# Interleaving retention and memory tiles, with all memory gates made in the projection, in a two-layer hybrid decoder step

## The chip, the core and the metric

One program runs on one core of a Trainium2 chip. The metric is the device time of one execution in microseconds, the median of several runs. The engines are named as in the profile: PE is TensorE's matmul, PEld its weight load, DVE is VectorE, ACT is ScalarE, POOL is GpSimd, SP is SyncE. All arithmetic is float32. What a measurement of this kernel can tell from no change is about 0.2%.

## The reference, cut to what matters

Two layers, each a mixing block and a routed expert block, run over 512 prompt positions (four tiles of 128) and 64 decode positions (8 sequences of 8, one tile of 64 rows). The mixing block projects the tokens once to 3340 columns and splits them among four groups of 4 heads of 64. The change touches groups B, C and the cached part of D:

```python
# B, retention (chunks of 128; r is the state)
s = einsum('bhld,bhmd->bhlm', qc, kc) * decay
o = einsum('bhlm,bhmd->bhld', s, vc) + einsum('bhld,bhde->bhle', qc, r) * q_dec
r = c_dec * r + einsum('bhld,bhle->bhde', kc * k_dec, vc)
# C, mLSTM memory (c, n, m are the state)
b = cumsum(lfc, -1);  a = b + m[..., None]
dmat = where(causal, b[..., :, None] - b[..., None, :] + ic[..., None, :], -inf)
m_t = maximum(a, max(dmat, -1))
w_in = exp(dmat - m_t[..., None]);  w_st = exp(a - m_t)
s = einsum('bhld,bhmd->bhlm', qc, kc) * w_in
num = einsum('bhlm,bhmd->bhld', s, vc) + w_st[..., None] * einsum('bhld,bhde->bhle', qc, c)
den = sum(s, -1) + w_st * einsum('bhld,bhd->bhl', qc, n)
h = num / maximum(abs(den), exp(-m_t))[..., None]
# D for the decode rows: 8 new queries of each sequence against 2048 cached keys and values
lp = einsum('bqhd,bkhd->bhqk', q, k_past) * scale + cn[..., :, None] + suffix[..., None, :]
p = softmax(concatenate([lp, ln], -1), -1)
```

The decode rows of B and C start from a state per sequence, the prompt rows from zero; every state is an output.

## The kernel before, in words

Each layer runs its stages one after the other: the projection (PE products L2064 to L2092, DVE `take_product` L1261), B (retention), C (memory), D (attention), the output projection, and the experts. Beside B, C and D, the cached attention of the 8 decode sequences is threaded into the same instruction streams by hand: each engine has a function `cache_step(u)` (PE L2225, ACT L986, DVE L1512), and `cache_steps(n)` calls put the next n of 72 steps at chosen places. Step u turns four 128x128 key blocks on PE (L2235) into PSUM bank 0, ACT copies them out, and PE multiplies them with the queries one step later (L2198). Eight steps make one sequence; its softmax runs in the eight steps behind (turning the scores L2208, the maxima L2250 and L2256, then the values, L2217 to L2222). POOL gathers each sequence's keys in two halves of 1 MB (`gather_keys`, L877) and values of 2 MB (L873); there is one buffer for keys and one for values, so a half is fetched when PE has turned the half before it (signal e_kps), four steps before it is needed.

B's loop (PE L2281, DVE L1550, ACT L1009) goes over five tiles, one at a time: PE turns q and k (`turn_qk`, L2008), ACT copies them, PE makes the scores (L2142), DVE weights them (`sw`), PE multiplies with the values and the state (`mixed`, L2157), updates the state (L2301), and DVE adds up output and state. The next tile's `turn_qk` waits for the state of the tile before (b_state). Three cached steps lie in a tile (B_STEPS, L445). Only one tile's set of buffers (qkT, sw, kd, vx) exists.

C's loop (PE L2309, DVE L1586, ACT L1024) is the same with five cached steps a tile, plus the gates: for every tile a diagonal matrix is broadcast by PE (L2320), DVE scans it for the running maximum (L1599), ACT makes the weights by exp, a last row is broadcast (L2331), and two small exps follow (ACT L1044 on). The decode tile of B and C (t == NP) spreads queries and keys over sequences by masks (`sample_queries` L1486, `sample_keys` L1496, PE `sample_update` L2176) and has 16 products of the states (L2173).

`keep_busy` (PE L1976) multiplies constant tables into an unused bank, 512 columns at a time; 18 such fillers (36 instructions) run in B and C of a layer, among them one in each sequence's step g == 4 (L2254).

The order on SP (L749 to L772): after the projection it loads 24 pieces of decode state and reloads the tokens x (five tiles), then waits for B's end and stores 8 pieces of retention state, then for C's end and stores 16 pieces of memory state, of which 8 have 4-byte elements.

Of the kernel before, what the change touches and what calls it, by code (L numbers as in the profile page):

```python
# [14 lines left out]
P = 128  # L15
# [86 lines left out]
def summed(pair, name):  # L102
# [9 lines left out]
    "s_in": 384, "rs_out": 128, "cs_out": 256, "wout_in": 16, "ln_par": 64, "r_w": 112, "logf_gathered": 128,  # L112
    "k_gathered0": 128, "k_gathered1": 128, "v_gathered": 128, "tokens_sent": 160, "y_init": 5, "outputs_back0": 32,
    "outputs_back1": 32, "outputs_back2": 32, "outputs_back3": 32, "outputs_back4": 32, "xT_sb": 20, "gelu_done": 1,
    "norm_rs": 1, "stored": 240, "chain_a": 7, "f_exp": 1, "silu_done": 1, "e_Tsb": 5, "b_Tsb": 10, "e_ksb": 64,
    "sigm_done": 1, "e_rsb": 8, "e_p": 8, "c_Tsb": 10, "c_vx": 5, "c_w": 20, "c_exps": 5, "c_gs": 5, "d_Tsb": 8,
    "d_exp": 16, "d_pTsb": 16, "rms_r": 3, "o_low": 1, "o_rstd": 5, "r_exp": 3, "rows_moved": 2,
    "n_std": 5, "idx_set": 2, "chain_v": 315, "z_sb": N_UNITS[0], "norm_sum": 1, "ws_s8": 1, "va_ready": 1, "w_sums": SUMS[0],
    "f_in": 1, "ws_sb": 2, "f_gates": 1, "gate_sb": 1, "e_tot": 1, "e_cumsb": 1, "b_kd": 5, "b_sw": 5, "b_state": 5,
    "e_pm": 8, "e_dg": 8, "qm_q": 2, "qm_sb": 2, "e_xs": 8, "km_sb": 8, "e_lf": 8, "e_ym": 8, "c_free": 1, "c_dg": 5,  # L120
    "c_t": 5, "c_mt": 5, "c_gin": 5, "c_kd": 5, "c_sw": 5, "c_cd": 5, "d_dg": 4, "d_ncr": 4, "d_lgx": 16, "d_y": 4,
    "rms_s": 3, "merged": 3, "m_sb": 10, "y_free": 5, "o_var": 5, "ln_n": 5, "r_lg": 1, "r_e2": 1, "r_picked": 3,
    "planned": 2, "n_mean": 5, "n_done": 5, "xT_ps": 20, "z_ps": N_UNITS[0], "ws_ps": 2, "gate_ps": 1, "a_ps": 1, "d_cum": 1,
    "e_T": 1, "e_cumps": 1, "b_T": 5, "e_kps": 64, "b_sc": 5, "e_row": 64, "b_out": 5, "b_up": 4, "e_psum": 8,
    "e_s": 8, "e_mt": 8, "e_bc": 8, "qm_ps": 2, "km_used": 8, "e_pv": 8, "c_T": 5, "c_row": 5, "c_sc": 5, "c_last": 5,
    "c_out": 5, "c_up": 5, "d_T": 4, "d_row": 4, "d_lg": 16, "d_pT": 16, "d_o": 16, "m_ps": 10, "e_fin": 1, "o_ps": 5,
# [3 lines left out]
def make_tables():  # L130
# [29 lines left out]
    reset = np.zeros((P, HEADS, P))  # L160
    reset[:, :, 0] = RESET
    put("reset", reset)
# [6 lines left out]
    reset = np.zeros((NS, HEADS, NS))  # L169
    reset[:, :, ::DEC_SEQ] = RESET  # L170
    put("reset_s", reset)
    half = np.repeat(np.arange(2), HD)
    put("last_of", (j[:, None, None] == DEC_SEQ * (2 * np.arange(BP)[:, None] + half) + DEC_SEQ - 1))
    put("seq_of", (2 * np.arange(BP)[:, None] + half[:, None, None] == block))
# [10 lines left out]
    put("q_dec_s", np.exp(log_g * (step[:, None] + 1.0)))  # L185
# [3 lines left out]
    put("c_dec_s", np.tile(np.exp(log_g * DEC_SEQ), (P, 1)))  # L189
    put("start", np.where(i[:, None] == 0, 0.0, NEG))  # L190
# [53 lines left out]
def decoder(nc, d):  # L244

    ctx = ExitStack()
    with ctx:
# [34 lines left out]
        small = sb("small", [P, 600])  # L282
# [26 lines left out]
        def stat(w):  # L309

            cut[0] += w
            assert cut[0] <= 600, cut[0]
            return small[:, cut[0] - w:cut[0]]
# [13 lines left out]
        qkT = carve(r2, 512, 4, P)  # L327
        sw = carve(r2, 1024, HEADS, P)
        wexp = carve(r2, 1536, HEADS, P)
        mrow = carve(r2, 2048, HEADS, P)  # L330
        diag = carve(r2, 2560, HEADS, P)
        kd = carve(r2, 3072, GW)
        vx = carve(r2, 3328, HEADS, HD + 1)
        mix = carve(r2, 3588, HEADS, HD + 1)
        mrow_flat = mrow.rearrange("p a b -> p (a b)")
# [5 lines left out]
        rs = carve(xT, 0, BP, HEADS, HD)  # L341
        cs = carve(xT, 1024, BP, HEADS, HD + 1)
        qm = carve(xT, 2064, BP, HEADS, NS)
        km = carve(xT, 3088, DEC_BATCH, HD)
        qd2 = carve(xT, 3600, HEADS, 2 * HD)
# [98 lines left out]

        B_STEPS, C_STEPS, D_STEPS = (1, 1, 1), (1, 1, 2, 1), (1, 1)  # L445
        MT, BC, NEW = 0, P, 420
        CU = HEADS * (HD + 1)
        rows = [P] * NP + [NS]
        tiles = range(NT)

# [2207 lines left out]
```

## Time and profile before

| what | value |
|---|---|
| median of 3 runs | 1592.13 us (1591.2 to 1593.54) |
| span of the profiled execution (its own time is not listed apart from it) | 1596.3 us |
| PE busy | 1420.5 us, 89% of the span |
| DVE busy | 752.8 us, 47% |
| ACT busy | 315.0 us, 20% |
| POOL busy | 132.5 us, 8% |
| moved by DMA | 314.48 MB, mean 197 GB/s |

The profile is one execution on the hardware profiler. A busy PE is not a PE at its peak, since matmuls are pipelined and their ends are modelled. "PEclk" is the granted clock of TensorE as a share of 2.4 GHz: 1.00 is 2.4 GHz, 0.50 is 1.2 GHz. A float32 product is two instructions (x8 for four products), a turn (transpose) is one. In a timeline row stand the start, the duration, the engine, the line, the operation and how many instructions were merged, and in brackets the idle time before it and what ended it. Line L1222 is the helper of every two-input DVE operation and L927 that of every ACT operation, so these go by tiles.

### The profile page before, as it was taken

The numbers are of one execution on the slowest core, as the hardware profiler recorded it, in microseconds if no ns is written. First come the engines' busy times: TensorE is split into PE (matmuls) and PEld (weight loads), VectorE is DVE, ScalarE is ACT, GpSimd is POOL, SyncE is SP. The second block draws the span as 40 slices with busy tenths as digits, with TensorE's granted clock in tenths as the row PEclk, the third lists the DMA queues.
The fourth block names the chain that finished last, engine by engine and source line by source line (L and its number), as shares of the span: only waits on it lengthen the run. The fifth ranks groups of instructions, "written<-read, shape, count | busy, mean of one in ns | idle before, by whom it ended". The sixth has DMA issues, their size and how long they took to land.

```text
span 1596.3 us, 20123 instructions
## 1 busy us (share of the span) xinstructions
PE 1420.5 (89%) x7652; PEld 797.8 (50%) x7652; DVE 752.8 (47%) x1550; ACT 315.0 (20%) x653; POOL 132.5 (8%) x118
## 2 busy tenths in 40 slices
PE   8999988888989879999599999878989996999980
PEld 6454455555554535544246554645656444445540
DVE  4586544765674431111526764467468525111116
ACT  1010022332320111211211001333334001211112
POOL 0000200100000050000200020000100002300002
PEclk9999988899979879999799999989998996999995
DMA  9319663357542349999702322543883305799985
GB/s 298 106 35 285 212 192 121 133 144 167 156 174 61 132 157 384 405 409 392 265 20 108 106 88 82 183 171 117 144 162 132 108 1 237 270 405 405 411 323 178
DMA packets 138448, 314.48 MB, mean 197 GB/s; under 512 B 52100, under 2 KB 83844, under 8 KB 117252
## 3 DMA queue, kind: packets, MB, share of 16 engines
q1 hardware_dynamic: 110384, 195.30, 34.7%
q0 software_dynamic: 12672, 86.51, 17.9%
q10 hardware_dynamic: 15316, 31.62, 5.5%
q8 instruction: 51, 0.84, 0.2%
q14 instruction: 25, 0.20, 0.0%
HBM read 266.05 MB, written 47.35 MB: 196 GB/s over the span
## 4 chain that ended last, share of the span: by engine, by line
PE 64%; DVE 14%; issue 14%; DMA 4%; ACT 2%; POOL 1%; ACTq 0%; POOLq 0%; DVEq 0%; SPq 0%
PE ps L2091 15%; PE ps L2459 7%; PE ps L2131 6%; PE ps L2527 4%; DVE ring L1222 3%; PE ps L2235 3%; PE ps L2074 2%; DVE z L1222 2%; DMA kbuf<-in_cache_k,idx_k 2%; PE ps L1979 2%; PE ps L2534 2%; PE ps L2564 2%; PE ps L2198 2%; PE ps L2164 1%; PE ps L1990 1%
## 5 line engine op out<-in xcount | busy, mean ns | idle before, releaser
L1222 DVE TENSOR_TENSOR z<-z,ps 128x512 f32<-128x512 f32 (+1 forms) x118 | 68.3, 600 | 290.1 <-ACT z L927 208.2
L2091 PE MATMUL ps<-ring,x 128*128 128x512 f32 x400 | 177.1, 600 | 0.0
L927 ACT ACTIVATE ring<-ps 128x512 f32<-128x512 f32 (+2 forms) x186 | 96.0, 539 | 345.5 <-PE ps L2235 171.8
L2527 PE MATMUL ps<-ring,z 128*128 128x512 f32 x304 | 140.3, 616 | 1.7 <-ACT z L927 1.6
L927 ACT ACTIVATE z<-ps 128x512 f32<-128x512 f32 (+3 forms) x137 | 71.6, 535 | 343.8 <-PE ps L2527 129.9
L2091 PEld LDWEIGHTS ps<-ring,x 128*128 128x128 f32 x400 | 75.7, 191 | 93.1 <-issue 92.7
L2235 PE MATMUL ps<-tab,kbuf 128*128 128x128 f32 x512 | 87.2, 297 | 10.6 <-ACT ring L927 4.5
L2527 PEld LDWEIGHTS ps<-ring,z 128*128 128x128 f32 x304 | 58.0, 196 | 70.2 <-issue 69.2
L879 POOL DMA_INDIRECT kbuf<-in_cache_k,idx_k x32 | 33.1, 1035 | 648.2 <-DVE small L1455 327.0
L2235 PEld LDWEIGHTS ps<-tab,kbuf 128*128 128x128 f32 x512 | 62.4, 151 | 24.4 <-issue 9.7
L2131 PE MATMUL ps<-ring,xT 128*128 128x512 f32 (+1 forms) x192 | 73.7, 543 | 0.8 <-ACT xT L927 0.8
L2091 PE MATMUL ps<-ring,xT 128*128 128x512 f32 x160 | 70.5, 593 | 0.0
L2534 PE MATMUL ps<-ring,z 128*64 128x256 f32 x608 | 69.8, 382 | 0.1
L1222 DVE TENSOR_TENSOR z<-ps,vbuf 128x512 f32<-128x512 f32 (+3 forms) x64 | 34.0, 532 | 73.8 <-PE ps L2131 38.8
L2564 PE MATMUL ps<-ring,z 128*128 128x512 f32 x152 | 68.6, 594 | 0.0
L927 ACT ACTIVATE xT<-ps 128x512 f32<-128x512 f32 (+3 forms) x88 | 38.7, 474 | 150.0 <-PE ps L1990 144.7
L1222 DVE TENSOR_TENSOR ring<-ps,ring 128x512 f32<-128x512 f32 (+5 forms) x84 | 38.6, 477 | 56.3 <-PE ps L2373 32.8
L1222 DVE TENSOR_TENSOR ring<-ring 128x32 f32<-128x32 f32 (+1 forms) x55 | 62.9, 1145 | 1.4
L2459 PE MATMUL ps<-kbuf,xT 128*128 128x512 f32 x128 | 60.2, 626 | 3.0 <-DVE xT L1222 3.0
L1979 PE MATMUL ps<-tab 128*128 128x512 f32 x84 | 50.7, 714 | 8.5 <-DVE small L1534 8.5
L2198 PE MATMUL ps<-ring 128*32 128x128 f32 x1024 | 57.3, 298 | 0.0
L2459 PE MATMUL ps<-ring,xT 128*128 128x512 f32 x128 | 56.2, 592 | 0.0
(278 smaller groups left out, 2022.0 us busy)
## 6 DMA issues: line engine op xcount, KB each, us to landing
ring<-in_w SPq DMA_DIRECT2D x114, 1024.0 KB, 9.6
ring<-in_w_in SPq DMA_DIRECT2D x16, 1024.0 KB, 5.9
expert_rows<-zero SPq DMA_DIRECT2D x1, 13056.0 KB, 54.1
expert_rows<-z ACTq DMA_DIRECT2D x19, 512.0 KB, 7.9
z<-expert_rows ACTq DMA_DIRECT2D x17, 512.0 KB, 10.9
ring<-in_w_in SPq DMA_DIRECT2D x4, 2048.0 KB, 13.7
z<-expert_rows ACTq DMA_DIRECT2D x19, 256.0 KB, 8.8
expert_rows<-z ACTq DMA_DIRECT2D x38, 128.0 KB, 6.0
```

The source lines that it names most:

```text
L879: pool.indirect_dma_start(kbuf[:, half * w:(half + 1) * w], None, ck, bass.IndirectOffsetOnAxis(idx_k[:, half, b:b + 1], 0)).then_inc(k_in ...
L927: return nc.scalar.activation(out, in_, fn, **kw)
L1222: return V.tensor_tensor(out, a, b, op)
L1979: mm(ps[:, bank, :], idn, T("dec"), start=True, stop=True)
L2091: m = mm(ps[:, bank, :], turned[:, k, :], part[:, k, :], start=(k == 0), stop=(k == QK - 1))
L2131: m = mm(ps[0:n, i % 4, 0:w], xTv[:, k, t * P:t * P + n], weights[:, k, :], start=(k == 0), stop=(k == KD - 1))
L2198: m = mm(ps[a * HQ:(a + 1) * HQ, 1, r * P:(r + 1) * P], qz[:, pair, j, :], kTs[u % 2][:, a * P:(a + 1) * P], start=(pair == 0), stop=(pair ...
L2235: m = tr(ps[:, 0, a * P:(a + 1) * P], kv[:, g // 2 * 4 + a, g % 2 * P:(g % 2 + 1) * P], idn)
L2459: m = mm(ps[0:n, bank + hf, :], xTv[:, k, t * P:t * P + n], w_out[hf][:, k, :], start=(k == 0), stop=(k == KD - 1))
L2527: m = mm(ps[:, 2, :].rearrange("p (w f) -> p w f", w=2), xgT[0][:, q, :], w13[0][:, :, q, :], start=(q == 0), stop=(q == KD - 1))
L2534: m = mm(ps[w * HALF:(w + 1) * HALF, 3, 0:2 * BLOCK], xgT_half[:, q, :], w13[1][:, w, q, :], start=(q == 0), stop=(q == KD - 1))
L2564: m = mm(ps[:, 4 + hf, :], hT[0][:, c, :], w2[0][:, c, hf * SLAB:(hf + 1) * SLAB], start=(c == 0), stop=(c == 1))
```

## The change

B and C become one list of ten tile steps, `MIX`, in the order B0, C0, B1, C1, ... B4, C4. Buffers exist twice (qkT, sw, kd, vx), so a step's turning is issued two steps ahead and its scores one step ahead. Between them lie five cached steps (2, 1, 2). C's gates for all tiles are made in the last unit pairs of the projection: one running maximum over all 512 positions (a scan over 4 partitions), turned back to columns, last rows broadcast, and one exp over 80 columns; the weights' rows are broadcast ahead of the first tile and kept in the buffer of x. Hence x is reloaded after the mixing. The cached sequence gets a ninth step: maxima, exp and values each come one step later. The decode tiles keep their states by head instead of by sequence (12 DMAs in, 12 out, with the same element sizes), spread values instead of keys, and both states are stored at the end. No filler is left. The cut of the diff:

```diff
+        wexp = carve(x_words, 0, HEADS, SEQ)
-        CACHE_STEPS = 8 * (DEC_BATCH + 1)
-        B_STEPS, C_STEPS, D_STEPS = (1, 1, 1), (1, 1, 2, 1), (1, 1)
+        CACHE_STEPS = 8 * (DEC_BATCH + 1) + 1
+        MIX = [(kind, t) for t in range(NT) for kind in "bc"]
+        M_STEPS, D_STEPS = (2, 1, 2), (1, 1)
...
     # SP
+            sp.wait_ge(mix_state, upto(mix_state, 2 * NT - 1))
+            for at, pair, st in of_heads("ret_sample"):
+                sp.dma_start(st.rearrange("o b d e -> d (o b) e"), rs4[at, pair]).then_inc(rs_out, 16)
+            sp.wait_ge(mix_state, upto(mix_state, 2 * NT))
+            for at, pair, st in of_heads("mlstm_c_sample"):
+                sp.dma_start(st.rearrange("o b d e -> d (o b) e"), cs4[at, pair, :, 0:HD]).then_inc(cs_out, 16)
+            for at, pair, st in of_heads("mlstm_n_sample"):
...
             for t in tiles:
                 sp.dma_start(x[0:rows[t], t, :], row).then_inc(s_x1, 16)
-            sp.wait_ge(b_state, upto(b_state, NT))
...
     # DVE, in the projection's last pair
+                if u == ("M5", last, 1):
+                    dve.wait_ge(g_row, upto(g_row, 1))
+                    V.tensor_tensor_scan(rrow[:, 0:SEQ], rrow[:, 0:SEQ], ps[0:HEADS, 6, :], 0.0, ALU.add, ALU.max)
...
     # DVE, the mixing loop
+            for i in range(2 * NT - 2):
+                outputs(i)
+                state(i)
+                cache_steps(M_STEPS[0])
+                weigh(i + 1)
+                cache_steps(M_STEPS[1])
+                keys(i + 2)
...
     # PE
+            def scores(i):
+                n, qk = rows[MIX[i][1]], qkT[i % 2]
+                pe.wait_ge(mix_Tsb, upto(mix_Tsb, 2 * i + 2))
+                if i > 0:
+                    pe.wait_ge(mix_y, upto(mix_y, i))
...
     # PE, the cached step
+                if j > 0 and g == 0:
+                    cache_values(j - 1)
-                if j >= 0 and g == 2:
+                if j >= 0 and g == 3:
                     pe.wait_ge(e_pm, upto(e_pm, j + 1))
                     tr(ps[0:HQ, 2, MT:MT + P], pmax, idn).then_inc(e_mt, 1)
-                if j >= 0 and g == 4:
-                    if j >= 1:
-                        pe.wait_ge(e_ym, upto(e_ym, j))
-                    keep_busy(3, 1)
+                if j >= 0 and g == 5:
                     pe.wait_ge(e_dg, upto(e_dg, j + 1))
                     mm(ps[:, 2, BC:BC + HQ], T("ones", HQ), pdiag[0:HQ], start=True, stop=True).then_inc(e_bc, 1)
-                if g == 7 and j >= 0:
-                    cache_values(j)
...
     # PE, the mixing
+            turn_queries(0)
+            for h in range(3):
+                broadcast_row(h)
+            scores(0)
+            for h in range(3, HEADS + 1):
+                broadcast_row(h)
+            cache_steps(2)
+            turn_queries(1)
+            cache_steps(1)
+            for i in range(2 * NT - 2):
+                mixed(i)
+                update(i)
+                cache_steps(M_STEPS[0])
+                scores(i + 1)
+                cache_steps(M_STEPS[1])
+                turn_queries(i + 2)
+                cache_steps(M_STEPS[2])
+            i = 2 * NT - 2
+            mixed(i)
+            cache_steps(1)
+            scores(i + 1)
+            cache_steps(1)
+            sample_update(i)
+            cache_steps(2)
+            mixed(i + 1)
+            cache_steps(1)
+            sample_update(i + 1)
+            cache_steps(2)
```

`mixed(i)` has 4 products with the values and 4 with the state for a prompt tile, and 4 and 32 (64 rows deep, 64 columns) for a decode tile; `update(i)` has 4 products of 64 columns, `sample_update(i)` 4 of 512 columns.

## Rows read from the trace of the kernel before

**Rows 1.** The page, the chain that ended last, by engine.
```profile
PE 64%; DVE 14%; issue 14%; DMA 4%; ACT 2%; POOL 1%; ACTq 0%; POOLq 0%; DVEq 0%; SPq 0%
```
**Rows 2.** Busy us by stretch: PE, PEld, DVE, ACT, POOL; PEclk, DMA share, GB/s.
```profile
207.80:376.40 168.60, 145.26 (x1320) 96.53 (x1321) 93.41 (x242) 51.80 (x116) 15.99 (x17) 0.90 0.50 157
376.40:457.00 80.60, 71.05 (x538) 46.14 (x537) 55.37 (x121) 31.88 (x80) 4.66 (x5) 0.90 0.66 156
985.70:1149.60 163.90, 140.31 (x1303) 92.72 (x1307) 93.41 (x243) 51.58 (x116) 16.06 (x17) 0.93 0.54 160
```
**Rows 3.** Timeline, PE and DVE of one retention tile, second layer.
```profile
992.31 0.65 PE L2012 MATMUL ps<-tab,z 128*128 128x128 f32 x4 [0.49 <-DVE ret L1222]
992.80 0.60 PE L2235 MATMUL ps<-tab,kbuf 128*128 128x128 f32 x4
993.33 0.43 PE L2198 MATMUL ps<-ring 128*32 128x128 f32 x8
993.68 1.13 PE L1979 MATMUL ps<-tab 128*128 128x512 f32 x2
994.74 0.71 PE L2148 MATMUL ps<-ring 64*128 64x128 f32 x8
995.57 0.69 DVE L1222 TENSOR_TENSOR ring<-ps,tab 128x512 f32<-128x512 f32 x1 [2.86 <-PE ps L2148]
...
996.33 1.10 PE L2164 MATMUL ps<-z,ring 128*128 128x64 f32 x8
997.36 0.66 PE L2169 MATMUL ps<-ret,ring 64*128 64x64 f32 x8
997.95 0.71 PE L2301 MATMUL ps<-z,ring 128*128 128x128 f32 x4
...
999.95 0.66 PE L2012 MATMUL ps<-tab,z 128*128 128x128 f32 x4 [0.50 <-DVE ret L1222]
```
**Rows 4.** Timeline, PE's further work for one cached sequence, first layer.
```profile
265.72 0.66 PE L2208 MATMUL ps<-tab,ring 128*128 128x128 f32 x4
...
287.61 1.91 PE L2217 MATMUL ps<-vbuf,ring 128*32 128x256 f32 x32
289.45 0.62 PE L2219 MATMUL ps<-z,ring 64*32 64x256 f32 x2
290.92 0.24 PE L2222 MATMUL ps<-tab,small 128*32 128x1 f32 x8 [0.85 <-DVE small L1541]
```
**Rows 5.** Timeline, decode rows' state products, and narrow 512-column products.
```profile
1022.50 2.08 PE L2173 MATMUL ps<-xT 128*64 128x64 f32 x32
...
440.83 1.12 PE L2371 MATMUL ps<-xT 64*128 64x512 f32 x2
```
**Rows 6.** Timeline, a retention tile of the first layer.
```profile
222.09 0.66 PE L2012 MATMUL ps<-tab,z 128*128 128x128 f32 x4 [0.50 <-DVE ret L1222]
...
225.05 1.13 PE L2148 MATMUL ps<-ring 64*128 64x128 f32 x8 [1.51 <-ACT ring L927]
...
233.84 1.12 PE L2012 MATMUL ps<-tab,z 128*128 128x128 f32 x4
```
**Rows 7.** Busy time by stretch (columns as in Rows 2), chosen by PEclk.
```profile
225.20:235.30 10.10, 10.10 (x63) 8.14 (x64) 2.83 (x7) 2.38 (x6) 0.93 (x1) 0.50 0.78 283
985.70:1044.00 58.30, 48.17 (x506) 34.47 (x506) 27.68 (x61) 19.13 (x35) 5.63 (x6) 1.00 0.64 205
1143.20:1150.00 6.80, 6.80 (x54) 4.72 (x57) 3.08 (x6) 1.74 (x3) 0.94 (x1) 0.51 0.09 16
```
**Rows 8.** The chain in order of time, and PE's wait, first layer's D.
```profile
391.25 14.70 DMA kbuf<-in_cache_k,idx_k
...
406.00 1.06 PE L2235 MATMUL ps<-tab,kbuf 128*128 128x128 f32 x4 [1.77 <-DMA kbuf<-in_cache_k,idx_k]
```
**Rows 9.** DMA issues by line with median us to landing, 200 to 470 us.
```profile
x<-in_x_prompt SPq DMA_DIRECT2D x4, 512.0 KB, 6.3
...
kbuf<-in_cache_k,idx_k POOLq DMA_INDIRECT x14, 6.0
```

More of the change, by code:

```diff
@@ L184, in make_tables @@
     put("q_dec", np.exp(log_g[by_parity] * (i[:, None] + 1.0)))
-    put("q_dec_s", np.exp(log_g * (step[:, None] + 1.0)))
+    put("q_dec_s", np.exp(log_g[by_parity] * (step[:, None] + 1.0)))
     put("k_dec", np.exp(log_g * (P - 1.0 - i[:, None])) * SCALE)
@@ L188, in make_tables @@
     put("c_dec", np.exp(log_g.reshape(PAIRS, 2).T * P)[half])
-    put("c_dec_s", np.tile(np.exp(log_g * DEC_SEQ), (P, 1)))
-    put("start", np.where(i[:, None] == 0, 0.0, NEG))
+    put("c_dec_s", np.exp(log_g.reshape(PAIRS, 2).T * DEC_SEQ)[half])
     put("start_s", np.where(step[:, None] == 0, 0.0, NEG))
@@ new lines, in scalar_layer @@
+            turned(0)
+            f(Zall("c_o"), Zall("c_o"), ACT.Sigmoid).then_inc(sigm_done, 1)
+            cache_steps(1)
+            memory_values(0)
+            cache_steps(1)
+            turned(1)
+            for h in range(HEADS):
+                memory_weights(0, h)
+            cache_steps(1)
+            for i in range(2 * NT):
+                t = MIX[i][1] + 1
+                early = MIX[i][0] == "c" and t < NT
+                if i < 2 * NT - 2:
+                    cache_steps(1)
+                    if early:
+                        memory_values(t)
+                    cache_steps(1)
+                    if early:
+                        memory_weights(t, 0)
+                    cache_steps(1)
+                    if early:
+                        memory_weights(t, 1)
+                    turned(i + 2)
+                    cache_steps(1)
+                    if early:
+                        memory_weights(t, 2)
+                    cache_steps(1)
+                    if early:
+                        memory_weights(t, 3)
+                else:
+                    cache_steps(4 if i == 2 * NT - 2 else 3)
+                if i == 2 * NP - 1:
+                    act.wait_ge(mix_state, upto(mix_state, 2 * NP))
@@ L1659, in vector_layer, with keys @@
-            cache_steps(1)
+            def keys(i):
+                kind, t = MIX[i]
+                n, end = rows[t], "_s" if t == NP else ""
+                K = heads(kd[i % 2][0:n])
+                if kind == "b":
+                    m = tt(K, heads(Z(t, "b_k", n)), b3(T("k_dec" + end, n), HD), ALU.mult)
+                else:
+                    m = V.scalar_tensor_tensor(K, heads(Z(t, "c_k", n)), SCALE, b3(g_in[0:n, t * HEADS:(t + 1) * HEADS], HD), ALU.mult, ALU.mult)
+                m.then_inc(mix_kd, 1)
@@ new lines, in vector_layer @@
+            i = 2 * NT - 2
+            outputs(i)
+            cache_steps(1)
+            dve.wait_ge(mix_out, upto(mix_out, i + 1))
+            sample_queries(i + 1)
+            weigh(i + 1)
+            cache_steps(1)
+            state(i)
+            for h in range(2):
+                sample_values(i + 1, h)
+            cache_steps(2)
+            for h in range(2, HEADS):
+                sample_values(i + 1, h)
+            outputs(i + 1)
+            cache_steps(1)
+            state(i + 1)
@@ L2174, in mixed @@
[L2174 to L2183 removed]
+                    st = rs4 if kind == "b" else cs4
@@ new lines, in mixed @@
+                    pe.wait_ge(s_in, upto(s_in, 16 * 3 * HEADS))
+                    pe.wait_ge(qm_sb, upto(qm_sb, 1 if kind == "b" else 2))
+                    for pair in range(PAIRS):
+                        for b in range(DEC_BATCH):
+                            for par in range(2):
+                                at = slice(par * HD, (par + 1) * HD)
+                                m = mm(ps[0:n, 6 + par, INTER + pair * w:INTER + (pair + 1) * w], qm[at, pair, b, :], st[at, pair, b, :],
+                                       start=(b == 0), stop=(b == DEC_BATCH - 1))
```

694 lines of the change are left out of this document (315 added, 379 removed).

## The prediction

> **What bounds the kernel now.** The first thing read is the page's chain of work that ended last: PE holds 64% of it, DVE 14% [rows 1]. Most of PE's share is projection and experts, which the change leaves alone, so the second view is the busy time by stretch. B and C take 168.6 us in the first layer (207.8 to 376.4) and 163.9 in the second; D takes 80.6 behind it [rows 2]. The reader is to see three things there. PE is busy 86% of B and C, so no other engine can be the bound (DVE 55%, ACT 31%). The granted clock is 0.90 and 0.93; with 1.2 and 2.4 GHz as the only levels, that is 20% and 14% of the time at 1.2 GHz. And DMA is half busy. The third view is the timeline of one tile [rows 3]. It takes 7.64 us (992.31 to 999.95) with three cached steps in it, and its order is turn, copy, scores, weighting, products, state, next turn: PE waits 0.49 us for DVE's state at its start and DVE 2.86 us for PE's scores. PE's queue fills most of those gaps with cached steps, and one with a filler of 1.13 us that computes nothing. So what the change can save is PE's work on gates, fillers and waits, not PE's products: the time afterwards is found by adding up PE's work.
>
> **The change part by part, at 2.4 GHz.** A cached step costs PE 0.60 + 0.43 = 1.03 us [rows 3]. A sequence needs besides 0.66 for its scores, 1.91 for its values and five smaller pieces of 0.62 to 0.24, 1.96 in all [rows 4]: 4.53 us in eight steps.
>
> *The loop.* One of the eight prompt tile steps has the turn (0.65), scores (0.71), products with values and state (1.10 + 0.66) and the update. The new update has eight narrow instructions for four wide ones: between 0.71 (the old one) and 1.10 (eight instructions of the same depth), and I take 1.10, since the count decides more than the columns [rows 3]. That is 4.22. Five cached steps are 5.15, and 5/8 of a sequence's extras 2.83: 12.2 us, 97.6 for eight. Neighbouring rows overlap by about 0.07 us (992.80 + 0.60 against 993.33), some 1 us over 14 hand-offs; I let that pay for the waits where two cached steps stand side by side and the second must wait for ACT's copy.
>
> *Ahead of the loop.* A turn (0.65), four broadcasts of 512 columns priced as the filler (1.13 each), scores (0.71), a small broadcast (0.5, an estimate from the 0.43 row), a second turn and three cached steps (3.09): 10.1. DVE's part beside it is five operations of at most 0.69 and some small ones; PE waits for the first two only.
>
> *The decode tiles.* 64 state instructions at 2.08/32 = 0.065 are 4.2 us [rows 5], with 0.7 for the values 4.9, twice 9.8. Scores 0.5. Four products of 512 columns at 1.12 for two instructions are 4.5 [rows 5], twice 9.0, and the decay's twelve small ones 1.0. Seven cached steps 7.2, extras 4.0. At the end PE waits for DVE's last state (some 2,100 columns, 2.8 us at 0.69 for 512) behind two cached steps: 0.7. Sum 32.2.
>
> *Hand-overs.* `outputs` now waits for the update instead of the products, and DVE's cached operations queue behind it. Where a sequence's maximum, exp or value step falls on the two cached steps right after a memory tile's update, PE waits for it: from the order of the steps I count three or four such places a layer, 0.5 to 1.5 us each by DVE's rows, so 2 to 5; I take 2, as the ninth step gives each link one step more. The clock-free sum is 97.6 + 10.1 + 32.2 + 2 = 142 us a layer.
>
> *The gates in the projection.* DVE's scan, copies and subtractions and PE's turns move into units where a wide product follows every few us. The cover is DVE's idle time between two units; without it PE waits for the scan once. The trace of before has no such operation there: bounds are -1 us (PE's forget sums are merged into the first sums) and +1.4 (two passes of 0.69), and I take 0. POOL's first key gather starts after the later gate signal, long ahead of its use.
>
> *The clock.* A tile of 7.64 us took 11.75 us (222.09 to 233.84) where 8.64 of it, from 225.20 on, ran at 1.2 GHz [rows 6, 7]. All of the difference would be 0.48 us lost per slow us; without the 1.51 us wait that preceded it, 0.30. I take 0.4. With the same share of slow time as now, 17%, the stretch becomes 142 / (1 - 0.4 x 0.17) = 152.4 us. It saves 16.2 and 11.5: 27.7 us.
>
> *D and the queues.* SP stores both states at the end of the mixing and then reloads x (2.4 MB), which used to ride beside B. ACT's D waits for the retention stores, which start one tile step earlier and are done by then. But the key half issued at 391.25 already takes 14.70 us to land where the median is 6.0, and PE waits 1.77 us for it [rows 8, 9]. The new traffic lies in the same stretch: between 0 and 14 us a layer (2.4 MB at the keys' 1 MB in 6.0 us, if all of it fell on a wait); I take 3, nearest to the 1.77. A filler or two of D go: -0.7. Two layers: +4.6.
>
> The sum is -27.7 + 4.6 = -23.1. It was made against the profiled execution, whose span of 1596.3 us lies 4.2 above the median of the runs; taken off the median it gives **1569 us**.
>
> **The rivals.** *The clock falls without fillers (slower).* Its place is the loop of eight tile steps and the two decode tiles. With a share s at 1.2 GHz the stretch takes 142 / (1 - 0.4 s); it decides from s = 0.33 on (granted clock 0.83), where 164 + 2.3 meets today's mean of 166. At s = 0.5 it is 177.5, or 27 us over both layers with D: 1619. For it: the fall at 225.20 follows a wait of 1.51 us [rows 6], the decode tiles' narrow products stand beside a fall from 1143.20 [rows 7], and there were seven falls in B and C although fillers were there. Against it: from 985.70 to 1044.00 PE was busy 83% and stayed at 2.4 GHz [rows 7], with only four fillers in it, and the new loop has no long wait that I can see. The Trainium skill ("TensorE: Matmul & The Clock Gate", Part 1) has it that the throttled state is the default and that activity releases it. By that rule the fillers are worth their time and the change costs the 27 us; the falls agree with it, the 58 us at full clock with few fillers do not speak for so large a share. Chance 0.2.
>
> *The clock stays up.* The loop is denser than B's tiles, so it may hold 2.4 GHz throughout: 142 a layer, 48.5 saved less 4.6: 1548. For it the same 58 us. Chance 0.2.
>
> *The waits come back.* If every tile step waits 1 us more (DVE's queue blocked at `outputs` while PE needs a maximum, or keys that land late because eight cached steps now pass in some 20 us), ten a layer give 20 us back: 1589. For it: the key buffer is single, and only four steps lie between a half's issue and its use. Against it: 6.0 us to land against some 10 us. Chance 0.15, half of it faster.
>
> That the change does nothing at all would need PE's work not to shrink, which the removed gates and fillers exclude.
>
> **How the numbers follow.** The forecast with a slow share of 0.1 to 0.25 and the bounds of the unknown terms (1555 to 1583) has 0.45; the rivals have 0.2, 0.2 and 0.15. About 0.2% (3 us) is what a measurement can tell. Faster: 0.45 + 0.2 + 0.08 = 0.73; same 0.05 and slower 0.22 from the first and the third rival. The range runs from 1535 (full clock, no cost in D, no hand-over waits) to 1606 (slow share just beyond the deciding point); it leaves out the worse half of the first rival and some of the low end.
>
> **What would show it.** In the changed profile B and C should end some 152 us after they began, with PE's granted clock near 0.9; a tile step should take 12 to 13 us at 2.4 GHz. Key waits in D should be longer than 1.77 us. It would be wrong if the granted clock is below 0.83, if a tile step takes over 14 us at 2.4 GHz, or if D grows by over 10 us.

## The result, and the profile after

The changed kernel takes **1516.5 us** (median of 4 runs, 1499.9 to 1521.9) against 1591.7 for the kernel before: ratio 0.951, interval 0.945 to 0.956 (ratios compare fast runs alone, with a 95% interval). Its runs spread by 1.5%, far more than the 0.2% that was assumed. The profiled execution took 1513.5 us, with a span of 1511.7. The forecast was 1569, its range began at 1535. The direction was right and the size was not: 75 us were saved, not 23.

The chain that ended last, by engine, answers [rows 1]:

```profile
PE 67%; issue 15%; DVE 8%; DMA 4%; ACT 3%; POOL 2%; ACTq 1%; SPq 0%; POOLq 0%; DVEq 0%
```

DVE's share fell from 14% to 8%. Next, the busy time by stretch, columns as in [rows 2], cut at the same pieces of work to within 1 us: the mixing (B and C together) and D of the first layer, then of the second.

```profile
207.83:333.80 125.97, 115.84 (x1336) 76.46 (x1337) 63.94 (x152) 51.14 (x108) 16.34 (x17) 0.91 0.66 198
333.80:418.56 84.76, 77.78 (x522) 50.63 (x520) 55.26 (x120) 30.98 (x78) 4.89 (x5) 0.77 0.55 164
949.63:1072.00 122.37, 113.59 (x1331) 76.69 (x1335) 63.51 (x150) 51.14 (x108) 16.15 (x17) 0.92 0.68 204
1072.00:1146.67 74.67, 67.55 (x531) 44.48 (x522) 55.71 (x122) 30.82 (x78) 4.92 (x5) 0.90 0.62 187
```

Against 168.6 and 163.9 us [rows 2] the mixing is 42.6 and 41.5 us shorter, at the same granted clock (0.91 and 0.92). D is 4.2 us longer in the first layer, where the clock fell to 0.77. In the second it is 7.5 us shorter (82.2 us before, between the same pieces of work). These four sum to -87.4 us; the spans differ by 84.6, so the other stages lost 2.8. (The medians differ by 75: the profiled execution of before lies above its median, that of after below.) In the first layer the mixing starts where it did (207.83 against 207.82). In the second, the projection up to the first turn takes 124.2 us (825.42 to 949.63) instead of 121.7 (864.03 to 985.70), which is most of the 2.8.

PE's timeline of one step, a memory tile of the first layer at 2.4 GHz, answers [rows 3]:

```profile
232.22 1.11 PE L2245 MATMUL ps<-ring 128*128 128x65 f32 x8
233.25 0.66 PE L2251 MATMUL ps<-mem,ring 64*128 64x65 f32 x8
233.85 0.45 PE L2270 MATMUL ps<-ring 128*64 128x65 f32 x8
234.23 0.66 PE L2345 MATMUL ps<-tab,kbuf 128*128 128x128 f32 x4
234.81 0.42 PE L2306 MATMUL ps<-ring 128*32 128x128 f32 x8
235.17 0.42 PE L2356 MATMUL ps<-ring 128*64 128x32 f32 x4
235.57 0.66 PE L2345 MATMUL ps<-tab,kbuf 128*128 128x128 f32 x4
236.16 0.43 PE L2306 MATMUL ps<-ring 128*32 128x128 f32 x8
236.51 0.66 PE L2316 MATMUL ps<-tab,ring 128*128 128x128 f32 x4
237.10 0.71 PE L2223 MATMUL ps<-ring 64*128 64x128 f32 x8
237.75 0.66 PE L2345 MATMUL ps<-tab,kbuf 128*128 128x128 f32 x4
...
238.69 0.66 PE L2054 MATMUL ps<-tab,z 128*128 128x128 f32 x4
...
240.67 0.63 PE L2345 MATMUL ps<-tab,kbuf 128*128 128x128 f32 x4 [0.32 <-ACT ring L913]
241.23 0.42 PE L2306 MATMUL ps<-ring 128*32 128x128 f32 x8
```

Read the starts, not the durations. The update (L2270) starts at 233.85 and the next piece at 234.23. Each piece that needn't wait begins 0.02 to 0.16 us before the one above it ends. The next step starts at 241.59, so this one took 9.37 us; its 18 pieces last 10.29 us and it waits 0.32. Over the eight prompt steps (223.00 to 307.73, 84.73 us or 10.6 a step, the clock at 1.00) the durations add up to 89.6 us and the waits to 5.5.

The decode tiles, on PE and then on ACT:

```profile
308.24 2.03 PE L2260 MATMUL ps<-xT 64*64 64x64 f32 x63
...
314.73 0.63 PE L2345 MATMUL ps<-tab,kbuf 128*128 128x128 f32 x4 [2.61 <-ACT ring L913]
...
315.87 3.68 PE L2290 MATMUL ps<-x,ring 64*64 64x512 f32 x8
...
329.05 1.94 PE L2290 MATMUL ps<-x,ring 64*64 64x512 f32 x8
```

```profile
310.84 1.61 ACTq L920 DMA_DIRECT2D out_mlstm_n_prompt<-mem  x1
...
313.99 0.60 ACT L913 ACTIVATE ring<-ps 128x512 f32<-128x512 f32 x1 [5.68 <-issue]
```

63 of the 64 state instructions take 2.03 us, the update of the decode states 3.68 us at 1.2 GHz and 1.94 at 2.4. ACT issues eight stores from 307.48 on, copies nothing for 5.7 us, and PE waits 2.61 us behind that.

### The profile page after: what moved, and what is told of

Read it like the earlier page. It is cut to its first block, busy times and chain, and to the rows that moved or that the text cites. A ratio compares the mean times of both kernels' runs of the same rounds, so it can differ in the third digit from the quotient of the medians.

```text
span 1511.7 us, 19926 instructions
## 1 busy us (share of the span) xinstructions
PE 1363.7 (90%) x7656; PEld 766.2 (51%) x7656; DVE 700.2 (46%) x1397; ACT 315.0 (21%) x637; POOL 131.9 (9%) x118
## 3 DMA queue, kind: packets, MB, share of 16 engines
q0 software_dynamic: 12672, 86.51, 16.9%
## 4 chain that ended last, share of the span: by engine, by line
PE 67%; issue 15%; DVE 8%; DMA 4%; ACT 3%; POOL 2%; ACTq 1%; SPq 0%; POOLq 0%; DVEq 0%
PE ps L2150 16%; PE ps L2521 7%; PE ps L2196 6%; PE ps L2589 4%; PE ps L2345 4%; PE ps L2133 2%; PE ps L2306 2%; DVE z L1228 2%; PE ps L2596 2%; PE ps L2327 2%; DMA ring<-in_w 2%; PE ps L2626 2%; ACT ring L913 1%; PE ps L2433 1%; PE ps L2032 1%
## 5 line engine op out<-in xcount | busy, mean ns | idle before, releaser
L2345 PE MATMUL ps<-tab,kbuf 128*128 128x128 f32 x512 | 87.9, 298 | 16.9 <-ACT ring L913 14.7
L1228 DVE TENSOR_TENSOR ring<-ps,ring 128x512 f32<-128x512 f32 (+6 forms) x74 | 32.4, 456 | 59.1 <-PE ps L2435 35.6
L2521 PE MATMUL ps<-kbuf,xT 128*128 128x512 f32 x128 | 56.8, 596 | 2.9 <-DVE xT L1228 2.9
L2596 PEld LDWEIGHTS ps<-ring,z 128*64 128x64 f32 x608 | 45.0, 137 | 19.6 <-issue 1.7
## 6 DMA issues: line engine op xcount, KB each, us to landing
expert_rows<-zero SPq DMA_DIRECT2D x1, 13056.0 KB, 54.3
```

The lines of the kernel that those rows point to most:

```text
L1228: return V.tensor_tensor(out, a, b, op)
L2345: m = tr(ps[:, 0, a * P:(a + 1) * P], kv[:, g // 2 * 4 + a, g % 2 * P:(g % 2 + 1) * P], idn)
L2521: m = mm(ps[0:n, bank + hf, :], xTv[:, k, t * P:t * P + n], w_out[hf][:, k, :], start=(k == 0), stop=(k == KD - 1))
L2596: m = mm(ps[w * HALF:(w + 1) * HALF, 3, 0:2 * BLOCK], xgT_half[:, q, :], w13[1][:, w, q, :], start=(q == 0), stop=(q == KD - 1))
```

## The experiments

They were timed in three groups, each beside the kernel before on the same chip, whose median was 1605.2, 1601.2 and 1605.4 us; so ratios are compared, not times. Where intervals overlap, the runs don't tell two kernels apart, and the mixing, from one profile each, has to speak. "Mixing" is the time from its first turn to D's first turn, first and second layer (171.2 and 167.3 in the profile of before, 128.9 and 125.9 after).

| kernel | ratio to before, interval | mixing, us | PEclk in it |
|---|---|---|---|
| changed, again | 0.940, 0.935 to 0.945 | 127.7, 125.4 | 0.91, 0.92 |
| one step in flight | 0.944, 0.940 to 0.948 | 130.9, 129.3 | 0.90, 0.89 |
| by kind | 0.945, 0.940 to 0.950 | 130.1, 130.1 | 0.88, 0.88 |
| eight steps | 0.944, 0.940 to 0.948 | 123.8, 125.7 | 0.93, 0.92 |
| three undone | 0.952, 0.949 to 0.955 | 135.7, 133.2 | 0.88, 0.88 |
| filler put back | 0.946, 0.941 to 0.951 | 130.5, 128.6 | 0.92, 0.92 |
| gate chain put back | 0.973, 0.969 to 0.977 | 160.7, 156.7 | 0.78, 0.80 |
| before without fillers | 1.005, 1.001 to 1.009 | 173.7, 181.5 | 0.81, 0.75 |
| before without gate chain | 0.990, 0.987 to 0.994 | 151.2, 150.0 | 0.97, 0.98 |
| before without either | 0.997, 0.993 to 1.001 | 164.0, 159.0 | 0.79, 0.83 |
| stores on SP | 0.938, 0.933 to 0.942 | 130.0, 127.6 | 0.88, 0.89 |
| prologue with cached steps | 0.941, 0.938 to 0.945 | 128.3, 129.6 | 0.88, 0.87 |

**The changed kernel again.**

> The changed kernel unchanged, beside the three others on the same chip. Every theory expects 1500 to 1522 us, as in the four runs so far. What it can tell: if the falls of PE's clock in D of the first layer (granted 0.77 in the first profile, 0.88 in the second layer) are a matter of chance, the profile of this run shows another pattern of falls, and the spread of about 20 us between runs is theirs; if they are fixed by the order of the work, they stand at the same places.

1506.0 us (1501.9 to 1522.0). The windows of D, first and second layer, in this profile:

```profile
335.10:422.20 87.10, 76.98 (x578) 50.04 (x576) 65.75 (x138) 32.44 (x80) 3.98 (x4) 0.88 0.58 168
1064.20:1162.80 98.60, 90.08 (x578) 59.23 (x575) 65.77 (x138) 32.90 (x80) 3.98 (x4) 0.74 0.50 148
```

Now it is the second layer's D that runs at 0.74, 11.5 us longer. The same program showed the deep fall in the other layer, so it is not fixed by the order of the work. Such a fall is worth some 11 us; that executions without it make up the spread of 20 is likely (in the profile of one step in flight, below, neither layer's D has it and the span is 1502.2), not shown.

**Before, without fillers.**

```diff
             def keep_busy(bank, times):
-                for _ in range(times):
-                    mm(ps[:, bank, :], idn, T("dec"), start=True, stop=True)
+                return
```

> The kernel before, with its 21 fillers of each layer (42 instructions, 25.2 us busy a layer in the profile of before) left out; nothing of the reference is left out. Theory 1 (fillers were work on the path, and a part of the saving is theirs): half of them stood in waits of PE that now show, half is saved: 1566 to 1580 us, granted clock within 0.02 of 0.925. Theory 2 (fillers hold the clock and pay for themselves): 1592 us or more, granted clock 0.90 or less. If all 25 us a layer were saved: 1542 us.

1612.0 us, 0.5% longer. The mixing of the second layer, columns as in [rows 2]:

```profile
988.90:1170.40 181.50, 150.50 (x1309) 104.63 (x1309) 94.49 (x243) 52.56 (x118) 17.35 (x18) 0.75 0.48 150
```

36 filler instructions fewer, and PE is busy for 150.5 us instead of 143.7, because the clock stood at 0.75 instead of 0.93; the stretch is 14.2 us longer, that of the first layer 2.5. Theory 2 holds: in the old order the fillers paid for themselves. Of the 92 us at 1.2 GHz in this stretch, 61 lie in its two decode tiles (1021.4 to 1054.4, granted clock 0.69, and 1122.4 to 1170.4, 0.57).

**One step in flight** (PE's part).

> The changed kernel with one tile step in flight: a step's turn and scores come after the products of the step before, with one, two and two cached steps between; gates in the projection, no fillers, alternation and buffers stay. Theory 1 (PE's own work sets the time, and five cached steps cover any wait whatever the order): 0 to 0.6 us a loop step, 16 steps, so 1516 to 1526 us. Theory 2 (having two steps in flight is what removed the waits): PE waits for ACT's copies (0.9 us) and DVE's weighting (0.7 us) in every step: 1.5 us or more each, 1540 us or more.

```diff
                 mixed(i)
                 update(i)
-                cache_steps(M_STEPS[0])
-                scores(i + 1)
-                cache_steps(M_STEPS[1])
-                turn_queries(i + 2)
-                cache_steps(M_STEPS[2])
+                cache_steps(1)
+                turn_queries(i + 1)
+                cache_steps(2)
+                scores(i + 1)
+                cache_steps(2)
```

1512.5 us; the mixing is 3.2 and 3.9 us longer, 0.4 to 0.5 us a step. Theory 1.

**By kind** (the order; two waits of ACT follow it).

```diff
-        MIX = [(kind, t) for t in range(NT) for kind in "bc"]
+        MIX = [(kind, t) for kind in "bc" for t in range(NP)] + [("b", NP), ("c", NP)]
```

> The changed kernel with the eight prompt steps in the order B0 to B3, C0 to C3 instead of alternating; two steps stay in flight, gates, cached steps and decode tiles stay. Theory 1 (a state is done well inside the five cached steps that follow its update, so alternation gives nothing): within 6 us of the changed kernel on the same chip (1506, ratio 0.940 to the kernel before). Theory 2 (alternation gives a state one more tile step of time, and that removed the wait of 0.5 us that B had in each tile and 0.9 to 1.4 us in C): 0.5 to 1.4 us a step, 8 to 20 us longer, ratio 0.945 to 0.953.

1513.5 us. The mixing is 2.4 and 4.7 us longer, at a clock 0.03 to 0.04 lower; PE's idle time in it is no longer (9.1 us against 9.5 and 8.8). Alternation took away no wait. The ratio, 0.945, stands at the edge of theory 2's range; its interval, from 0.940 on, doesn't settle it, but the idle time speaks against theory 2's cause.

**Eight steps to a sequence** (PE's part).

```diff
-                if j > 0 and g == 0:
-                    cache_values(j - 1)
...
-                if j >= 0 and g == 3:
+                if j >= 0 and g == 2:
                     pe.wait_ge(e_pm, upto(e_pm, j + 1))
...
-                if j >= 0 and g == 5:
+                if j >= 0 and g == 4:
                     pe.wait_ge(e_dg, upto(e_dg, j + 1))
...
+                if g == 7 and j >= 0:
+                    cache_values(j)
```

> The changed kernel with the cached sequence as before: maxima, broadcast, exp and values each one step earlier, so eight steps and no ninth. Theory 1 (slack between the links of the softmax is what keeps PE from waiting now that DVE's queue holds tile work beside it): a wait of 0.5 to 1.5 us at two or three links of each of the eight sequences, 8 to 30 us longer over both layers, and the granted clock falls by 0.01 or more, since PE's waits stand ahead of the falls. Theory 2 (the ninth step gives nothing): within 6 us of the changed kernel.

1513.5 us, and a mixing of 123.8 and 125.7 us: not longer. In the first layer PE does wait 3.6 us ahead of the turn of the maxima, where the changed kernel waits nowhere, but 5.3 us for ACT's copies instead of 7.6. The ninth step gave nothing that shows in the sum. Theory 1 falls.

**The three together**, by the three diffs above.

> The changed kernel with three parts undone at once: one tile step in flight, all retention tiles ahead of all memory tiles, eight steps to a cached sequence. Alone, each of these moved the time by less than 0.6%. Theory 1 (the parts that carry the saving are the gates' move into the projection and the decode tiles, and the three are worth little even together): 1506 to 1520 us, ratio to the kernel before up to 0.953. Theory 2 (each of the three covers for the others, so that alone none shows): 25 us or more above the changed kernel, 1531 us or more, with PE's granted clock below 0.915.

1527.5 us, 21.5 above the changed kernel where theory 1 allowed 14 and theory 2 asked 25. But the mixing grew by only 8.0 and 7.8 us; in the profile the first layer's D had the deep fall again (104.2 us from its first turn to the output projection, 87.1 above). So the three together are worth more than each alone, and about a fifth of the saving.

**The gate chain put back** (PE's part, and DVE's shortened).

```diff
                 update(i)
-                cache_steps(M_STEPS[0])
+                cache_steps(1)
+                if i % 2 == 0:
+                    pe.wait_ge(t_dg, upto(t_dg, i // 2 + 1))
+                    pe.wait_ge(mix_state, upto(mix_state, i + 1))
+                    mm(ps[:, 5, :], T("ones"), t_diag.rearrange("p a b -> p (a b)"), start=True, stop=True).then_inc(t_rw, 1)
+                cache_steps(1)
                 scores(i + 1)
-                cache_steps(M_STEPS[1])
+                cache_steps(1)
+                if i % 2 == 0:
+                    pe.wait_ge(t_mt, upto(t_mt, i // 2 + 1))
+                    mm(ps[:, 5, 0:2 * HEADS], T("last"), t_mtb, start=True, stop=True).then_inc(t_ls, 1)
                 turn_queries(i + 2)
                 cache_steps(M_STEPS[2])
+                if i % 2 == 0:
+                    pe.wait_ge(t_gi, upto(t_gi, i // 2 + 1))
...
+                    link(V.tensor_tensor_scan(t_flat, T("dec"), ps[:, 5, :], 0.0, ALU.add, ALU.max), t_ch)
+                    link(tt(t_diag, rep(T("ident"), HEADS), t_row, ALU.mult), t_ch)
+                    link(V.tensor_reduce(t_col, t_diag, AX.X, ALU.add), t_ch)
```

> The changed kernel with the old gate chain of each prompt memory tile put back as extra work, its results unused: DVE's diagonal, PE's broadcast of 512 columns, DVE's scan, product, reduction and four small operations, PE's last rows, DVE's five small ones and ACT's two small exps, each waiting for the one before as in the kernel before, 4 tiles a layer, 8 in all. Theory 1 (the gates are what held the memory tiles): a memory tile took 14.7 to 19.3 us with five cached steps before, against 10.6 for a step of the changed kernel, so 4 to 8 us each, 32 to 64 us in all: 1538 to 1570 us. Theory 2 (only PE's part of the chain counts, the rest is hidden by the cached steps and by the step in flight): 1.5 us each, 12 us in all, 1518 us.

1560.1 us, in the range of theory 1. The mixing of the two layers, then PE and DVE in one memory tile's chain:

```profile
207.80:368.50 160.70, 143.84 (x1382) 94.18 (x1383) 82.45 (x204) 53.30 (x117) 17.76 (x18) 0.78 0.53 158
973.30:1130.00 156.70, 138.22 (x1381) 91.60 (x1382) 82.60 (x204) 53.13 (x117) 17.18 (x18) 0.80 0.54 161
```

```profile
227.21 1.13 PE L2433 MATMUL ps<-xT,tab 128*128 128x512 f32 x2 [0.61 <-DVE xT L1238]
...
231.64 0.39 PE L2439 MATMUL ps<-small,tab 128*128 128x8 f32 x2 [0.92 <-DVE small L1697]
```

```profile
228.38 1.22 DVE L1691 TENSOR_TENSOR_SCAN xT<-tab,ps 128x512 f32<-128x512 f32 x1 [1.22 <-PE ps L2433]
229.63 0.69 DVE L1238 TENSOR_TENSOR xT<-tab,xT 128x512 f32<-128x512 f32 x1
230.36 0.69 DVE L1693 TENSOR_REDUCE small<-xT 128x4 f32<-128x512 f32 x1
```

The mixing is 33.0 and 31.3 us longer, some 8 us a chain. PE's idle time (the stretch less PE busy) rises from 9.5 and 8.8 to 16.9 and 18.5 us, 7 to 10 us; PE's own products of the chain are 4 times 1.5 us. That is 13 to 16 us. The other 16 to 20 are put down to the clock: 0.78 and 0.80 is 44% and 40% of the time at 1.2 GHz, 71 and 63 us against 23 and 20, and PE is busy longer by that much more than the chain's own products. So 43 to 48 more slow us cost about 0.4 us each, the price that the forecast took. The edit also makes PE wait for the state of the step and for the chain's end; the rows show no wait of PE for the latter, and DVE's diagonal, on which the broadcast waits, comes right behind the state.

**Before, without the gate chain, with and without fillers** (PE's part; DVE's and ACT's operations of the chain go likewise).

```diff
-                pe.wait_ge(c_dg, upto(c_dg, t + 1))
-                m = mm(ps[0:n, 5, 0:HEADS * n], T("ones", n)[:, 0:n], diag[0:n, :, 0:n], start=True, stop=True)
-                m.then_inc(c_row, 1)
...
-                pe.wait_ge(c_mt, upto(c_mt, t + 1))
-                mm(ps[0:n, 5, 0:2 * HEADS], T("last" if t < NP else "last_s", n), mtb[0:n, :], start=True, stop=True).then_inc(c_last, 1)
```

> The kernel before, with the gate chain of the memory tiles left out (running maxima, last rows and their weights; the weights' exps of the 512 columns stay): the memory outputs are not the reference's. Fillers stay. Theory 1 (the chain held the memory tiles): 4 tiles a layer shorter by 4 to 6 us and the decode tile by 3: 38 to 54 us less than the kernel before on the same chip, ratio 0.966 to 0.976. Theory 2 (only PE's part of it counts): 10 tiles times 1.4 us, 14 us, ratio 0.991.

> The same without the fillers: the gate chain of the memory tiles and the 42 filler instructions a layer left out of the kernel before. Theory 1 (fillers were needed because the gate chain made PE wait, and without it they are plain work): 25 us or more below the kernel with only the gates left out, ratio to the kernel before 0.95 to 0.96, near the changed kernel's 0.945. Theory 2 (fillers hold the clock beside the other waits of the old order): no gain over the kernel with only the gates left out, granted clock 0.90 or less.

1591.2 and 1603.2 us. The mixing of the second layer in the first of them:

```profile
987.60:1137.60 150.00, 130.68 (x1326) 86.74 (x1326) 72.88 (x175) 50.11 (x108) 16.89 (x18) 0.98 0.62 182
```

The mixing is 20.0 and 17.3 us shorter than in the profile of before, 37.3 in all, but the run only 14 us. The difference does not lie in the mixing. From the first layer's output projection to the second layer's projection, before and then without the gate chain:

```profile
470.68:864.03 393.35, 357.14 (x1413) 186.82 (x1415) 122.34 (x251) 63.12 (x116) 34.25 (x25) 0.93 0.65 245
452.00:865.90 413.90, 376.42 (x1497) 197.94 (x1499) 125.29 (x257) 66.75 (x123) 34.24 (x25) 0.93 0.67 252
```

PE runs 84 instructions more there, and the stretch is 20.6 us longer. The memory outputs of this kernel are not the reference's, so the router very likely sends tokens to other experts; that this is why the experts have more to do is argued, not shown. So the run's time says nothing of the chain, and the mixing decides: 37.3 us is at the edge of theory 1's 38 to 54 and far from theory 2's 14. In the second layer 13.5 of the 17.3 us lie in the four prompt tiles of the memory (67.8 us before, 54.3 without the chain).

Without fillers as well, the clock falls to 0.79 and 0.83 and the mixing takes 164.0 and 159.0 us, so more than half of the gain is gone; theory 1 of that run falls. It is not the chain alone that needed the fillers: most of the time at 1.2 GHz again lies in the two decode tiles, here of the second layer:

```profile
1024.80:1054.01 29.21, 21.76 (x225) 15.47 (x225) 13.77 (x31) 6.95 (x12) 2.74 (x3) 0.86 0.43 148
1107.57:1154.10 46.53, 40.87 (x315) 28.45 (x315) 15.79 (x34) 8.56 (x20) 4.66 (x5) 0.60 0.44 116
```

**One filler put back in each sequence.**

```diff
                 if j >= 0 and g == 5:
+                    if j >= 1:
+                        pe.wait_ge(e_ym, upto(e_ym, j))
+                    keep_busy(3, 1)
                     pe.wait_ge(e_dg, upto(e_dg, j + 1))
```

> The changed kernel with one filler (two instructions, 1.13 us at 2.4 GHz) in each cached sequence, ahead of the broadcast of its maxima, 8 in a layer, 16 in all. Leaving the fillers out of the kernel before made it 0.5% longer and added 96 us at 1.2 GHz. Theory 1 (the changed kernel no longer needs them, as PE has no waits in which they would stand): 16 times 1.0 us, some 12 to 18 us longer. Theory 2 (they hold the clock here too): the slow time in D (20 to 48 us a layer in the two profiles) goes to 20 or less in both layers, which gives back 0.4 us each: no change to 8 us shorter, with a smaller spread between runs.

1513.2 us (ratio 0.946 against 0.940, intervals overlapping). The mixing, with five fillers in it, is 2.8 and 3.2 us longer at a clock of 0.92. Here they are plain work, though less than theory 1's 12 to 18 us in all. D stood at 0.88 and 0.90, without a deep fall, as theory 2 asked; but so it did in some versions without a filler (one step in flight 0.90 and 0.88, by kind 0.90 and 0.90).

**Two attempts at what looked slow**: the eight stores that held ACT, issued by SP (the first diff); and cached steps among the broadcasts of the prologue (PE's part).

```diff
+            sp.wait_ge(mix_state, upto(mix_state, 2 * NP))
+            for par in range(2):
+                at = slice(par * HD, (par + 1) * HD)
+                sp.dma_start(d["ret_prompt"][L].rearrange("o a (pr r) d e -> r d (o a pr) e", r=2)[par], ret[at]).then_inc(stored, 16)
...
             sp.wait_ge(mix_state, upto(mix_state, 2 * NT - 1))
```

```diff
             turn_queries(0)
+            cache_steps(1)
             for h in range(3):
                 broadcast_row(h)
+            cache_steps(1)
             scores(0)
             for h in range(3, HEADS + 1):
                 broadcast_row(h)
-            cache_steps(2)
             turn_queries(1)
```

> The changed kernel with the eight stores of the prompt's states issued by SP instead of ACT. In the profile they hold ACT's queue for 5.7 us before the decode tiles (307.5 to 313.9), and PE waits 2.61 us behind that; 1.2 GHz follows for some 10 us. Theory 1: PE's wait goes and with it part of the slow stretch: 2.6 us and up to 4 us a layer, 1503 to 1512 us against 1516. Theory 2 (the decode tiles' narrow products bring the clock down, whatever PE waited before): only the wait goes, 1511 to 1514. Theory 3 (DVE or the value step is late next): no change.

> The changed kernel with one cached step ahead of the broadcasts of the gates' rows and one among them, instead of both behind them, and ACT's sigmoid behind these steps. The opening took 15.2 and 13.0 us where 10.1 were forecast; PE stands at 1.2 GHz in it for 10 to 14 us from the broadcasts on, whose operand has 4 rows. Theory 1 (dense work among the broadcasts holds the clock): the opening falls to 10 to 12 us in both layers, 4 to 8 us shorter in all. Theory 2 (the fall comes from the wait of 1.4 us and the broadcasts whatever stands between): no change within 4 us.

1507.0 and 1507.2 us, by ratio 0.938 and 0.941 against 0.940; the mixing is no shorter in either. In the first, PE's timeline where the wait of 2.61 us stood:

```profile
308.00 1.45 PE L2260 MATMUL ps<-xT 64*64 64x64 f32 x43
310.88 0.95 PE L2260 MATMUL ps<-xT 64*64 64x64 f32 x15 [1.43 <-issue]
312.35 0.61 PE L2260 MATMUL ps<-xT 64*64 64x64 f32 x5 [0.52 <-issue]
```

The wait for ACT is gone, and 1.95 us that the profile calls "issue", as it shows nothing that PE waited for, stand in its place; the update behind still takes 3.68 us at 1.2 GHz. In the second, the prologue of the first layer ended at 218.98 after 12.3 us, but the slow stretch reached into the loop and the mixing as a whole was no shorter. No version is shown to be faster than the changed kernel.

## Why the prediction was wrong, point by point

What failed is the sum of PE's work. Over both layers the mixing took 254.8 us, up to D's first turn, where 304.8 were forecast. The loop took 25.7 us less than its term, the decode tiles 7.4, the hand-overs 4; ahead of the loop 8.0 more. The 20.8 that were added for the clock are in these measured parts already. Even the rival with a full clock, at 1548, lies above the result. Besides, the sum ran to D's first turn but was set against 168.6 and 163.9 us, stretches that end 2.6 and 3.4 us ahead of it; against 171.2 and 167.3 the same sum saves 33.7 us, not 27.7.

*What bounds the kernel: right.* PE's work and waits set the mixing, before and after; PE is busy 92 to 93% of it after the change.

*The loop, 97.6 us: 84.7 (10.6 a step instead of 12.2), the largest miss.* Three terms. The update was taken at 1.10 us "since the count decides more than the columns"; it took 0.45, less than the old one, so 8 times 0.65 or 5.2 us. Here the step's own bracket, 0.71 to 1.10, did not hold the value: a bound from instructions of the same depth is none for narrower ones. The price of a cached sequence was spread evenly (5/8 a step), but values run behind their keys: four sets of values, not five, fall in the loop, some 2.5 us. The rest, about 5 us, is the adding of durations. They overlap by 10.4 us over the eight steps (89.6 + 5.5 - 84.7), 1.30 a step, where 1 us was allowed and given to the waits; the waits took 0.69. The trace of before could have shown it: the tile of [rows 3] starts anew after 7.64 us, while its twelve pieces last 8.09 and it waits 0.49.

*The decode tiles, 32.2 us: 29.0 and 28.1, at a clock of 0.82.* State products 2.03 us instead of 4.2, the update at 2.4 GHz 1.94 instead of 4.5: products of 64 partitions by 64 cost about half of what the wider rows of before [rows 5] suggested. Slow time and PE's wait for ACT took back most of it.

*Ahead of the loop, 10.1 us: 15.2 and 13.0.* The pieces are those forecast, but the granted clock was 0.55 and 0.65 over them; PE's only wait is 0.69 us for ACT. Three of the broadcasts (two instructions each) in the two layers, in the second ahead of the fall:

```profile
208.42 4.54 PE L2378 MATMUL ps<-rrow,tab 4*128 4x512 f32 x6
```

```profile
950.22 2.84 PE L2378 MATMUL ps<-rrow,tab 4*128 4x512 f32 x6
```

*Hand-overs, 2 us: 0.7* in the loop of either layer, where PE waits for DVE's maxima; they are among the waits counted above. The ninth step, by which they were kept small, was not needed.

*The gates in the projection, 0: -0.8 and +2.5.* The projection up to the first turn took 179.5 and 121.7 us before, 178.7 and 124.2 after. A fall of 3.4 us that stood in the first layer before stands in the second now; where both have it (the second layer of before without fillers, 123.4) the gates cost 0.8 us, inside the bounds.

*The clock: right in its price, in its share by luck.* 17% slow time was assumed at 0.4 us each; the mixing shows 18% and 16%. But the share was carried over from before, and the slow time lies elsewhere: the loop ran at 1.00 and 0.99, as the rival with the full clock had it, and the opening (0.55 and 0.65) and the decode tiles (0.82) hold nearly all of it. The rival that expected the fall had a real mechanism and one of its places right, since without fillers the old order fell to 0.75, most of it in the decode tiles. The change made these tiles anew; which part of the old ones brought the clock down no run separates. The Trainium skill ("TensorE: Matmul & The Clock Gate", Part 1) has activity release the clock; the runs agree, and show that dense work of one's own does it as well as fillers do (0.91 to 0.92 with none, 0.92 with five). One stretch fits less simply: the old memory decode tile without fillers and chain, at 0.60 with PE busy for 40.9 of 46.5 us.

*D, +2.3 us a layer: +4.2 and -7.5.* PE's rows in D of the second layer, before and then after:

```profile
L2235 PE MATMUL ps<-tab,kbuf 128*128 128x128 f32 x60 | 10.1, 296 | 3.5 <-DMA kbuf<-in_cache_k,idx_k 2.7 <-issue 0.8
...
L1979 PE MATMUL ps<-tab 128*128 128x512 f32 x6 | 4.3, 801 | 0.0
```

```profile
L2345 PE MATMUL ps<-tab,kbuf 128*128 128x128 f32 x56 | 8.5, 275 | 1.0 <-issue 0.8 <-DMA kbuf<-in_cache_k,idx_k 0.2
```

Three fillers went (4.3 us, where "a filler or two" at 0.7 were counted), the key wait went from 2.7 to 0.2 us instead of growing with the stores and the reload of x (in the first layer from 1.8 to none), and one cached step fewer lies there. In the first layer the fall to 0.77 hid all this.

*Where the 42 us a layer came from.* A path through the runs, each step the difference of two mixings in the table above, leads from before to the changed kernel, with one profile for each:

| step | first layer, us | second layer, us |
|---|---|---|
| fillers left out | +2.5 | +14.2 |
| gate chain left out too | -9.7 | -22.5 |
| to the changed kernel with three undone | -28.3 | -25.8 |
| to the changed kernel | -8.0 | -7.8 |

The third step holds what was not run alone: the new decode tiles, the narrow update, the second buffers and another spread of the cached steps. Rows point at the decode tiles. In the second layer of before, from the retention decode tile's turn to the first memory tile's and from the memory decode tile's turn to D's first, with seventeen cached steps; then both together after the change, with seven:

```profile
1016.44:1048.16 31.72, 24.90 (x236) 16.24 (x237) 14.52 (x30) 6.83 (x12) 2.23 (x3) 0.95 0.42 144
1115.93:1153.02 37.09, 34.13 (x330) 21.92 (x330) 18.99 (x48) 8.76 (x22) 4.67 (x5) 0.91 0.69 145
```

```profile
1047.45:1075.50 28.05, 24.69 (x321) 15.94 (x318) 15.65 (x31) 5.79 (x11) 2.81 (x3) 0.82 0.78 176
```

That is 40.8 us less. Ten cached steps at the forecast's price (1.03 and an eighth of 4.53) are 16, so some 25 us are left: an estimate from rows. The gate chain costs 31 to 33 us when it is put back into the new order, 17 to 20 when it is taken from the old with fillers, 10 and 23 without. So its size depends on what stands beside it, the parts don't add up in one way, and it is not shown which of the two is the larger. What lets D's clock fall in some executions stays open.

## What to carry to other kernels

Price a forecast from the starts of neighbouring rows, not from their durations, and first let the same list of prices reproduce a stretch of the kernel as it is; here it would have been several per cent too dear. A chain of small dependent operations costs more than its waits: here the waits and its work were 13 to 16 us of 31 to 33, the rest was the clock. Whether a filler pays depends on the work around it: here it still paid in the old order when the gate chain was gone (ratio 0.990 with fillers, 0.997 without), and no longer in the new one; so fillers should be tried again after each change of order. And where an experiment changes what the kernel computes, the stretch has to be compared and not the run, as later stages can follow the data.

## What the runs showed of the hardware that was not expected

Eight instructions (four products) with 64 or 65 columns on 64 of the output's partitions last 0.45 us, where eight on 128 partitions with the same depth last 1.10 to 1.11. The 63 state instructions of 64 by 64 in a row took 32 ns each (2.03 us), and with ACT's stores moved away PE stood idle for 1.95 us among them without a releaser in the profile. The same program's D took 85 to 87 us in one layer and 96 to 99 in the other, by a fall of the granted clock to 0.77 and 0.74 that chose a different layer each time.
